# Software-pipelined norm blocks with two square buffers and two factor buffers

**Profiler page.** The page is one execution under the profiler, slowest core; times in us unless marked ns, Lnnn a source line. Parts: engine busy times, 40 slices in busy tenths (PEclk is TensorE's granted clock), DMA queues, the critical chain, the costliest instruction groups (busy, mean ns, idle before and its releaser), DMA issues.

```text
span 2705.0 us, 37664 instructions; the slowest of 8 cores (2680.0 to 2705.0 us)
## 1 busy us (share of the span) xinstructions
PE 1941.7 (72%) x12464; PEld 1397.6 (52%) x12464; DVE 916.4 (34%) x1806; ACT 1084.6 (40%) x2036; POOL 349.4 (13%) x372
## 2 busy tenths in 40 slices
PE   3788678678678697777447786876876887778752
PEld 3378368467457454444133773763763773445410
DVE  1223323323323432323552332332332234322256
ACT  2433443443443224444634335335334332443364
POOL 1111011012021000001341101111110210000116
PEclk9777788788788796667768977988988887777766
DMA  5000000000010000012000000000000100110102
GB/s 158 16 1 17 16 1 17 9 9 9 12 36 1 16 17 16 17 24 49 17 16 16 1 16 16 1 16 16 1 17 16 25 16 1 24 25 24 47 15 110
DMA packets 97310, 59.32 MB, mean 22 GB/s; under 512 B 26946, under 2 KB 92516, under 8 KB 97124
## 3 DMA queue, kind: packets, MB, share of 16 engines
q1 hardware_dynamic: 97124, 56.92, 7.9%
HBM read 48.53 MB, written 8.39 MB: 21 GB/s over the span
## 4 chain that ended last, share of the span: by engine, by line
PE 64%; ACT 16%; DVE 8%; issue 7%; POOL 2%; DMA 2%; ACTq 0%; DVEq 0%; POOLq 0%; SPq 0%
PE pj L286 33%; PE pb L286 11%; PE pc L286 10%; PE po L286 3%; PE pr L286 3%; ACT L306 3%; ACT scr L306 3%; DVE x_tm L309 2%; ACT raw L306 1%; ACT sq L306 1%; POOL L2g L309 1%; DVE oT_all L320 1%; ACT L2g L306 1%; DVE scr L309 1%; ACT L1g L306 1%
## 5 line engine op out<-in xcount | busy, mean ns | idle before, releaser
L286 PE MATMUL pj<-xT,wbf 128*128 128x512 bf16 (+1 forms) x1792 | 428.4, 398 | 3.4 <-ACT zs L306 3.4
L286 PEld LDWEIGHTS pj<-xT,wbf 128*128 128x128 bf16 (+1 forms) x1792 | 186.6, 106 | 225.9 <-issue 59.3
L309 DVE TENSOR_TENSOR Pg<-Pg,pj 128x256 f32<-128x256 f32 x384 | 161.6, 421 | 323.8 <-PE pj L286 183.7
L286 PE MATMUL pj<-Pg,CB 128*128 128x128 f32 x1536 | 238.5, 281 | 7.3 <-DVE Pg L309 7.3
L286 PE MATMUL pb<-CB 128*128 128x128 f32 x1408 | 224.1, 307 | 27.1 <-ACT CB L324 27.1
L286 PE MATMUL pc<-CB 128*128 128x128 f32 x1408 | 218.2, 302 | 0.0
L286 PEld LDWEIGHTS pb<-CB 128*128 128x128 f32 x1408 | 199.0, 217 | 35.8 <-issue 35.8
L286 PEld LDWEIGHTS pj<-Pg,CB 128*128 128x128 f32 x1536 | 205.2, 195 | 14.0 <-issue 12.5
L286 PEld LDWEIGHTS pc<-CB 128*128 128x128 f32 x1408 | 196.7, 215 | 1.3
L286 PE MATMUL pj<-acc,oT_all 128*128 128x512 bf16 x512 | 138.7, 421 | 72.6 <-DVE x_tm L309 67.9
L306 ACT ACT_TABLE_LOAD x69 | 88.5, 1283 | 205.8 <-PE pa L286 97.6
(11 more groups left out here) (168 smaller groups left out, 3379.3 us busy)
## 6 DMA issues: line engine op xcount, KB each, us to landing
wst<-w_in SPq DMA_DIRECT2D x48, 512.0 KB, 4.4
x_tm<-x SPq DMA_DIRECT2D x16, 512.0 KB, 13.7
wst<-w_out SPq DMA_DIRECT2D x32, 256.0 KB, 3.0
y<-x_tm SPq DMA_DIRECT2D x16, 512.0 KB, 2.6
wst<-w_in SPq DMA_DIRECT2D x16, 256.0 KB, 3.6
CB<-ln_g SPq DMA_DIRECT2D x2, 512.0 KB, 6.0
CB<-ln_b SPq DMA_DIRECT2D x2, 512.0 KB, 6.0
w8st<-w_in SPq DMA_DIRECT2D x2, 64.0 KB, 3.5
```

What stands on the lines that cost most here:

```text
L286: s.op("pe", lambda e: e.matmul(out, lhsT=lhsT, rhs=rhs, start=start, stop=stop), reads=rd, writes=[out])
L309: s.op(eng, lambda e: e.tensor_tensor(out=out, in0=in0, in1=in1, op=op), reads=[in0, in1], writes=[out])
```

**Timings so far.**

| | before |
|---|---|
| time, median of 3 runs | 2695.77 us (2694.4 to 2706.39) |
| profiled execution | 2706.53 us, span of its slowest core 2705.0 us |
| spans of the 8 cores in it | 2680.0 to 2705.0 us |
| TensorE matmul busy | 1941.7 us, 72% of the span |
| ScalarE busy | 1084.6 us, 40% |
| VectorE busy | 916.4 us, 34% |
| GpSimd busy | 349.4 us, 13% |
| chain that ended last | TensorE 64%, ScalarE 16%, VectorE 8%, issue 7% |
| mean granted TensorE clock, per core | 0.803 to 0.816 of full speed |

**Task.**

```python
def l2norm(x):                    # on q and k of every DeltaNet head, width 128
    return x * lax.rsqrt(jnp.sum(x * x, axis=-1, keepdims=True) + NORM_EPS)

def head_rms_norm(o, g):          # on the output of every head, width 128
    o = o * lax.rsqrt(jnp.mean(o * o, axis=-1, keepdims=True) + NORM_EPS)
    return o * g

# per layer
q = l2norm(cq) * (DN_DK ** -0.5); k = l2norm(ck)
o_dn  = head_rms_norm(gated_delta_rule_chunked(q, k, v, g, beta), dn_norm_g) * silu(dn_z)
o_gla = head_rms_norm(gla_chunked(gq, gk, gv, log_f), gla_norm_g) * silu(g_z)
y = concat(o_dn, o_gla) @ w_out
x = layer_norm(DEEPNORM_ALPHA * x + y, ln_g, ln_b)
```

**Change tried.** A helper `rms_blocks` takes over the three norm loops. It issues Square and the sum of squares of blocks 0 and 1 first, and then, for each block, Ln, Exp and the multiplications, followed by Square and sum of the block two ahead. Squares alternate between `sq` and a new `sq2`; factors alternate between two buffers in all three places (`L1` and `L2`, which are free there) instead of the one `rk` in the RMS norms; the sums of the GLA norm go to the PSUM banks `pa` and `pb` instead of `pj`. Two unused sets of buffers, `attnG` and `ktok`, are dropped.

```diff
--- before.py
+++ after.py
@@ -261,7 +261,7 @@
         wT_sb = sb("wTg", [128, GT, 128], BF16)
         u_sb = sb("ug", [128, GT, 128], BF16)
         vnew = [sb("vnew_%d" % i, [128, 128], BF16) for i in range(NS)]
-        attnG = [sb("attnG_%d" % i, [128, 128], BF16) for i in range(NS)]
+        sq2 = sb("sq2", [128, 512], BF16)
         S32 = sb("S32", [128, 128])
         S_bf = sb("S_bf", [128, 128], BF16)
         sq = sb("sq", [128, 512], BF16)
@@ -270,7 +270,6 @@
         ebuf = [L1[0:64].rearrange("p g c -> p (g c)"), L2[0:64].rearrange("p g c -> p (g c)")]
         rawr = sb("rawr", [128, 4 + T], mybir.dt.float32r)
         dgw = sb("dgw", [128, 4, 128], mybir.dt.float32r)
-        ktok = [sb("ktok_%d" % i, [128, 64], BF16) for i in range(NS)]
         stat = sb("stat", [128, 64])
 
         pj = [ps("pj%d" % i, [128, 512]) for i in range(2)]
@@ -383,6 +382,26 @@
                 tt("pool", z, z, lnb_t, ALU.add)
                 if last:
                     s.dma("sp", y_d[(t0 + j) * 128:(t0 + j + 1) * 128, :], z)
+
+        def rms_blocks(src, ln_scale, out_fn, rkbufs):
+            sqb = (sq[:], sq2[:])
+            pbk = (pa, pb)
+
+            def stage1(tb):
+                act(sqb[tb % 2], src(tb), AF.Square)
+                mm(pbk[tb % 2][:, :], ones_bf[:], sqb[tb % 2])
+
+            def stage2(tb):
+                rkb = rkbufs[tb % 2]
+                act(rkb, pbk[tb % 2][:, :], AF.Ln, bias=EPS, scale=ln_scale)
+                act(rkb, rkb, AF.Exp, scale=-0.5)
+                out_fn(tb, rkb)
+            stage1(0)
+            stage1(1)
+            for tb in range(4):
+                stage2(tb)
+                if tb + 2 < 4:
+                    stage1(tb + 2)
 
         def outproj_w(rh, buf2d):
             wob = buf2d.rearrange("p (k c) -> p k c", k=4)
@@ -567,18 +586,13 @@
                         act(dst[:, sl] if ci == 2 else acc[:, sl], p[:, :], AF.Silu)
 
                 def l2n(ci, dst):
-                    for tb in range(4):
+                    def outf(tb, rkb):
                         sl = slice(tb * 512, (tb + 1) * 512)
-                        rkb = sil[tb % 2]
-                        act(sq[:], acc[:, sl], AF.Square)
-                        p2 = pa if tb % 2 == 0 else pb
-                        mm(p2[:, :], ones_bf[:], sq[:])
-                        act(rkb, p2[:, :], AF.Ln, bias=EPS)
-                        act(rkb, rkb, AF.Exp, scale=-0.5)
                         if ci == 0:
                             stt(dst[:, sl], acc[:, sl], 128.0 ** -0.5, rkb, ALU.mult, ALU.mult)
                         else:
                             tt("dve", dst[:, sl], acc[:, sl], rkb, ALU.mult)
+                    rms_blocks(lambda tb: acc[:, tb * 512:(tb + 1) * 512], 1.0, outf, sil)
 
                 def proj_z():
                     wb = load_w(w_in_l[:, :, 1536 + h * 128:1536 + (h + 1) * 128], 128)
@@ -695,16 +709,11 @@
                         dbg("TT0", TT_bf[:, 0, :])
                 if h < 3:
                     part_a(h + 1, 0)
-                for tb in range(4):
+                def outf_e(tb, rkb, h=h):
                     sl = slice(tb * 512, (tb + 1) * 512)
-                    osl = raw[:, 3 + tb * 512:3 + (tb + 1) * 512]
-                    act(sq[:], osl, AF.Square)
-                    p = pa if tb % 2 == 0 else pb
-                    mm(p[:, :], ones_bf[:], sq[:])
-                    act(rk, p[:, :], AF.Ln, bias=EPS, scale=1.0 / 128.0)
-                    act(rk, rk, AF.Exp, scale=-0.5)
-                    tt("dve", rk, rk, osl, ALU.mult)
-                    stt(oT_all[:, h, sl], rk, dng[:, 0:1], zs[:, sl], ALU.mult, ALU.mult)
+                    tt("dve", rkb, rkb, raw[:, 3 + tb * 512:3 + (tb + 1) * 512], ALU.mult)
+                    stt(oT_all[:, h, sl], rkb, dng[:, 0:1], zs[:, sl], ALU.mult, ALU.mult)
+                rms_blocks(lambda tb: raw[:, 3 + tb * 512:3 + (tb + 1) * 512], 1.0 / 128.0, outf_e, sil)
                 if h == 0:
                     dbg("o_raw0", raw[:, 3:3 + T])
                     dbg("oT0", oT_all[:, 0, :])
@@ -795,16 +804,12 @@
                             stt(Rn, Rp, elast[:, t - 1:t], pb[0:64, g * 128:(g + 1) * 128], ALU.mult, ALU.add)
                         act(Sn, Rn, AF.Copy, scale=elast[:, t:t + 1])
                     cp("act", oTg[:, t0 * 128:(t0 + 4) * 128], po[:, :])
-                for tb in range(4):
+                def outf_g(tb, rkb, h=h):
                     sl = slice(tb * 512, (tb + 1) * 512)
-                    osl = oTg[:, sl]
-                    act(sq[:], osl, AF.Square)
-                    p = pj[tb % 2]
-                    mm(p[:, :], ones_bf[:], sq[:])
-                    act(rk, p[:, :], AF.Ln, bias=EPS, scale=1.0 / 128.0)
-                    act(rk, rk, AF.Exp, scale=-0.5)
-                    tt("dve", rk, rk, osl, ALU.mult)
-                    stt(oT_all[:, h, sl], rk, glg[:, 0:1], zs[:, sl], ALU.mult, ALU.mult)
+                    tt("dve", rkb, rkb, oTg[:, sl], ALU.mult)
+                    stt(oT_all[:, h, sl], rkb, glg[:, 0:1], zs[:, sl], ALU.mult, ALU.mult)
+                rms_blocks(lambda tb: oTg[:, tb * 512:(tb + 1) * 512], 1.0 / 128.0, outf_g,
+                           (L1[:].rearrange("p g c -> p (g c)"), L2[:].rearrange("p g c -> p (g c)")))
                 if h == 0:
                     dbg("o_raw4", oTg)
                     dbg("oT4", oT_all[:, 0, :])
```

**Predicted.** TensorE was taken to stand behind each norm's four sums of squares, waiting for ScalarE. Savings of 57 us (L2) and 71 us (RMS) gave 2695.8 - 128 = 2568 us, leaned to 2565; range 2535 to 2595.

**After the run.** The edit saved 4.4% of the run time.

The changed kernel takes 2581.61 us (median of 9 runs), the kernel before 2699.61 us (10 runs, those of the table included): ratio 0.9558, 95% interval 0.9546 to 0.957, faster by 4.4%, 118 us by the medians. The forecast was 2565, with 2535 to 2595 as its range. The profiled execution took 2581.66 us; its cores span 2560.4 to 2580.1 us, with granted TensorE clocks of 0.823 to 0.833 of full speed (before 0.803 to 0.816). Busy times hardly move: TensorE 1927.8 us, ScalarE 1073.2, VectorE 915.2. What went is idle time.

The account below looks back on a forecast made before the run.

Parts of the forecast that it names:

- The sum: All 32 norms: ScalarE's idle time goes, 57 us in the 16 L2 norms and 71 us in the 16 RMS norms.
- No added cost: ScalarE in the norms: same instructions, and Square between Exp and Ln goes without a table load; nothing is added.
- the lean: TensorE's clock in the convolution behind the norm: shorter standstills may spare some of its fall, so 2565 instead of 2568 us.
- The way to slower: 24 projections of 7 us behind the norms stay at clock 0.50, 7 us more each, 168 us, giving 2735 us; slower: 0.02.
- The clock as the main cause: Rival in the follow-up runs: the gain comes from TensorE's granted clock; filled waits alone would give about 2600 us.

**Why the prediction was right.**

**The main cause.** The change takes ScalarE's idle time out of the chain of each of the 32 norms. Before, ScalarE waited 0.83 us per block of an L2 norm for a sum of squares whose Square it had only just issued, and 1.28 us per block of an RMS norm for VectorE to read the single factor buffer, and TensorE stood behind both. After, it goes from block to block without a wait, 1.73 us in an L2 norm instead of 2.66. From the first to the last sum of squares 128.0 us went from the 32 norms in the trace of core 7, and the kernel became 118 us faster (ratio 0.9558). With only the L2 norms pipelined it took 2640.6 us, with all of them 2581.6: about half each.

**The sum.** The forecast set 57 us for the 16 L2 norms (3.55 each) and 71 us for the 16 RMS norms (4.4 each). The stretches from the first to the last sum of squares saved 55.9 us (3.4 to 3.7 each) and 72.2 us (4.3 to 4.6 each). This part was right in mechanism and in size, because the new order could be laid out on paper from single durations: from the start of Ln to that of Exp 0.69 us, Exp to Square 0.53, Square to Ln 0.52. (For a block of an L2 norm the forecast set 1.77 us, where 2.66 less the idle 0.83 would be 1.83; 1.73 was measured.) The Trainium skill (ScalarE: Activation LUTs, section What ACT_TABLE_LOAD costs) gives an ACTIVATE, ScalarE's instruction for one function over a tile, with immediate operands 186 ns + 0.833 ns a column, by which 512 columns are an estimated 612 ns, and lets neighbours overlap by about 93 ns. The trace agrees: Square takes 614 to 616 ns in the median, and independent neighbours start 0.52 to 0.53 us apart; Exp, which reads what Ln has just written, shows no such overlap: it starts 0.69 us behind Ln, which takes 0.60.

**No added cost.** The forecast said that Square between Exp and Ln needs no load of a function table on ScalarE. That held: both kernels have 69 table loads.

**The term that was missing.** The forecast took all 4.4 us of an RMS norm as saved and leaned 3 us lower still, for a clock that would profit from shorter standstills. Behind the six DeltaNet RMS norms that the convolution of the next head's q follows, the clock took back 1.58 us each, 9.5 us in all. Before, the slow matmuls lay in the first two of the four convolution blocks (granted clock 0.54), hidden by the norm; now those run at the full level (1.00), TensorE waits 2.27 us for Silu, and the two blocks behind the wait run mostly at the low one (0.57). With six unused matmuls in that wait and nothing else altered, the clock there was 1.00, these blocks took 1.17 and 1.11 us instead of 1.67 and 1.91, and the stretch from this norm to the next shrank by 1.56 to 1.59 us in all six places. The kernel took 2564.5 us, 16 us less; the part beyond the 9.5 us lies in other stretches, and its cause is open. The Trainium skill (TensorE: Matmul & The Clock Gate, section What's actually happening) says that the throttled level is the default and that activity releases it; this run agrees, with 1.00 instead of 0.57 behind the filled wait.

The forecast missed by 17 us (2565 to 2581.6). On the way there, 9.5 us are that term, 1.5 us were lost in the two places where the output projection follows, and the 3 us of the lean went the wrong way; the kernel before took 2699.6 us over more runs, not the 2695.8 that the sum began with, which is 4 us more. That makes 18, but only the 9.5 us were tested by a run, and the agreement is in part luck: the stretches behind the norms of k, which the forecast took as unchanged, came out 12.6 us shorter on core 7 and between 3 us longer and 8 us shorter on five other cores.

**The way to slower.** It was that the 24 projections behind the norms stay at the low level and take 7 us more each. They did not: on core 7 those behind the DeltaNet RMS norms that lead to a next head take 7.41 to 7.69 us instead of 7.08, and nearly all those behind the L2 norms 7.08. The mechanism exists in this kernel, but with the two slow convolution blocks it cost 1.58 us a place, not 7.

**Which part of the change does it.** The forecast put the wait in the L2 norms down to the single square buffer as much as to the order. With one square buffer and the new order the norms lost only 20 of the 128 us, 0.6 us each, and the kernel took 2588.2 us, 8 us more: in the first norm the matmul that reads the buffer is done at 96.73 us, and the Square that writes it next starts at 98.74. In the RMS norms the order gains nothing without the second factor buffer. With the one factor buffer and the Squares still ahead, first Ln to last Ln took 9.43 us (9.42 before), and the kernel took 2662.9 us, 22 us more than with the RMS loops left as before. There TensorE came to its next work 3.1 us earlier, only to wait 3.93 us in one piece for the same Silu, and the matmuls behind it ran mostly at the low level (0.56 instead of 1.00); that this is the cause of the whole 22 us is not shown. Nor did a run give the RMS norms the second factor buffer in the old order; the L2 norms before were so built and still took 2.66 us a block, so both are likely needed.

**The clock as the main cause** is ruled out. With unused matmuls in the norms' waits of the kernel before, the granted clock rose to 0.829 to 0.840 (0.823 to 0.833 in the changed kernel), the 32 stretches took 293.3 us instead of 294.9, and the kernel gained 0.45% (2689.8 us).

**What to carry to other kernels.**

Where a short chain crosses engines once a block, lay out the new order from the single durations and look for the buffer that ends the wait: issue the producer two blocks ahead, and double first the buffer that the last engine reads; here the other one was worth 8 us of the 118. Then look at what stood behind the chain, because work that ran slowly in the shadow of a wait may have been free. With one factor buffer in the RMS norms, TensorE came earlier to a wait that had not moved: it gained nothing, and its matmuls behind that wait ran at 0.56 of full speed instead of 1.00.

**What of the hardware was not expected.**

The chunked DeltaNet stage between the norm of k and the RMS norm has the same instructions in every head and in all these kernels, yet on core 7 of the kernels before and after it takes 148 to 158 us (the first head's apart, which took 166 us before), longer where the granted clock is lower. Windows over this stage in two heads of the changed kernel:

```profile
313.50:471.00 157.50, 130.03 (x928) 111.73 (x929) 51.14 (x114) 56.25 (x108) 20.25 (x22) 0.84 0.03 8
516.40:665.60 149.20, 122.08 (x927) 104.68 (x928) 51.06 (x114) 56.34 (x108) 20.26 (x22) 0.89 0.03 8
```

ScalarE is busy for 56.3 us in both, and TensorE 8 us longer at a granted clock of 0.84 than at 0.89. The kernel before shows the same two ends (157.5 us at 0.84, 148.1 at 0.91). The eight such stages of a run together took 1217 to 1240 us on six cores of the kernel before, so a core can win or lose some 20 us that no instruction explains. In the kernel with one square buffer they took 1202 to 1217 us, in the changed kernel 1217 to 1228: that, with some 5 us less behind the norms of q, is how it lost 20 us in its norms and only 8 in its time. What makes one stage shorter and another longer was not tested.
